# A feed-forward up-projection in seven block products in place of eight, with the sums made on GpSimd and VectorE

**Trace summary.** The page is one execution under the profiler, slowest core; times in us unless marked ns, Lnnn a source line. Parts: engine busy times, 40 slices in busy tenths (PEclk is TensorE's granted clock), DMA queues, the critical chain, the costliest instruction groups (busy, mean ns, idle before and its releaser), DMA issues.

```text
span 2610.0 us, 44201 instructions
## 1 busy us (share of the span) xinstructions
PE 2543.2 (97%) x16256; PEld 2259.6 (87%) x16256; DVE 1892.5 (73%) x3606; ACT 997.7 (38%) x2220; POOL 504.1 (19%) x440
## 2 busy tenths in 40 slices
PE   6999999999999999999999999989999999999998
PEld 3899889889899989989989988989888888888887
DVE  5688778878878877777777777785666666666666
ACT  6644744554474373355355345333400000000002
POOL 1001401311220130000000000000344444433330
PEclk9999999999999999999999999999999999999999
DMA  7221231132122123223113213232121111111111
GB/s 225 73 65 28 49 86 41 36 90 54 33 70 61 24 58 81 44 49 86 42 35 97 47 34 93 75 113 73 49 65 46 47 46 48 49 49 49 49 41 65
DMA packets 221703, 160.85 MB, mean 62 GB/s; under 512 B 24720, under 2 KB 204024, under 8 KB 221488
## 3 DMA queue, kind: packets, MB, share of 16 engines
q1 hardware_dynamic: 208592, 149.98, 19.8%
q0 software_dynamic: 12896, 8.05, 3.1%
HBM read 141.67 MB, written 16.33 MB: 61 GB/s over the span
## 4 chain that ended last, share of the span: by engine, by line
PE 79%; DVE 13%; ACT 6%; issue 1%; DMA 0%; SPq 0%; DVEq 0%; ACTq 0%
PE bank L180 32%; PE bank L172 21%; PE bank L2185 9%; PE bank L1250 2%; PE bank L1003 2%; PE bank L1256 2%; DVE sig L1083 2%; PE bank L1584 1%; PE bank L1599 1%; PE bank L1602 1%; PE bank L1600 1%; PE bank L1207 1%; PE bank L1750 1%; DVE rows_region L1092 1%; DVE sig L1081 1%
## 5 line engine op out<-in xcount | busy, mean ns | idle before, releaser
L172 PE MATMUL bank<-wB_hi,h_hi 128*128 128x256 f32 x1024 | 297.1, 290 | 0.5 <-ACT sig L1055 0.2
L172 PE MATMUL bank<-wA_hi,h_hi 128*128 128x256 f32 x1024 | 296.5, 290 | 1.0 <-ACT feat_region L1040 0.4
L172 PE MATMUL bank<-wB_lo,h_hi 128*128 128x256 f32 x1024 | 296.3, 289 | 0.0
L172 PE MATMUL bank<-wB_hi,h_lo 128*128 128x256 f32 x1024 | 295.7, 289 | 0.0
L172 PE MATMUL bank<-wA_lo,h_hi 128*128 128x256 f32 x1024 | 295.2, 288 | 0.0
L172 PE MATMUL bank<-wA_hi,h_lo 128*128 128x256 f32 x1024 | 295.0, 288 | 0.0
L180 PE MATMUL bank<-h_hi,wA_hi 128*128 128x512 f32 x672 | 266.0, 396 | 3.1 <-DVE feat_region L1016 1.9
L180 PE MATMUL bank<-h_hi,wB_lo 128*128 128x512 f32 x672 | 265.7, 395 | 0.0
L180 PE MATMUL bank<-h_hi,wA_lo 128*128 128x512 f32 x672 | 265.7, 395 | 0.0
L180 PE MATMUL bank<-h_hi,wB_hi 128*128 128x512 f32 x672 | 265.6, 395 | 0.0
L180 PE MATMUL bank<-h_lo,wA_hi 128*128 128x512 f32 x672 | 265.5, 395 | 0.0
(11 more groups left out here) (394 smaller groups left out, 6036.1 us busy)
## 6 DMA issues: line engine op xcount, KB each, us to landing
w_raw<-in_w_in_dram SPq DMA_DIRECT2D x96, 512.0 KB, 4.0
w_raw<-in_w_ffn_up_dram SPq DMA_DIRECT2D x44, 512.0 KB, 3.9
rows_region<-in_ada_w_dram SPq DMA_DIRECT2D x64, 256.0 KB, 2.8
w_raw<-in_w_ffn_down_dram SPq DMA_DIRECT2D x22, 512.0 KB, 3.5
ada<-in_ada_w_dram SPq DMA_DIRECT2D x8, 1024.0 KB, 14.1
conv_in<-row_scratch SPq DMA_DIRECT2D x16, 512.0 KB, 4.5
rows_region<-in_x_dram SPq DMA_DIRECT2D x8, 512.0 KB, 7.3
w_raw<-in_w_in_dram SPq DMA_DIRECT2D x16, 256.0 KB, 2.9
```

The lines of the kernel that those rows point to most:

```text
L172: mm = nc.tensor.matmul(bank[:, n_out:n_out + n1 - n0], (h_hi, h_lo)[hp][:, k, t * P:t * P + P], buf[wp][:, k, n0:n1], start=(s == 0), sto ...
```

**Starting point.**

- time, median of 3 runs: 2612.41 us (2610.66 to 2617.94)
- time of the profiled execution: 2611.76 us
- its span in the profile: 2610.0 us
- TensorE busy (PE): 97% of the span
- VectorE busy (DVE): 73%
- ScalarE busy (ACT): 38%
- GpSimd busy (POOL): 19%
- granted TensorE clock, mean: 0.997
- chain that ended last: PE 79%, DVE 13%, ACT 6% of the span

**Computes.**

```python
D_MODEL = 1024
SEQ = 1024
D_FF = 2816

def swiglu(h, w_up, w_down):
    gate, val = jnp.split(h @ w_up, 2, axis=-1)
    return (jax.nn.silu(gate) * val) @ w_down

def reference(...):
    ...
        h = rmsnorm(x, norm_ffn[l]) * (1.0 + sc_ffn) + sh_ffn
        x = x + gt_ffn * swiglu(h, w_ffn_up[l], w_ffn_down[l])
    return rmsnorm(x, norm_final)
```

**Change tried.** From the fourth group of 128 hidden columns on, the product of the up weights (gate and value rows, two halves of the inner dimension) with h (two halves of the inner dimension, two halves of the tokens) is computed by a form of Strassen's scheme with seven products of 12 matmuls. The first three groups stay as they were, with eight. GpSimd makes the sums of weight blocks for every group; VectorE and ScalarE make the four sums of blocks of h once, during the first four groups, in memory that is free by then. The results of the products are combined in two PSUM accumulations and in SBUF buffers (p1, u2, u3, p5), which ScalarE copies out of PSUM. The whole part goes by groups of 128 hidden columns now, down units included (3 matmuls each), with the first three products of a group ahead of the down units of the group before. The sigmoid is made by ScalarE in three passes (exp, ln, exp) in place of one pass there and an addition and a reciprocal on VectorE. Two loads of the adaLN weights share a semaphore now. The diff, cut to its core (lines that are taken out stand in the kernel above):

```diff
-    hid = [over(f"hid_{h}", [P, 2, S], F32R, at_byte["rows_region"] + n * 8192) for n, h in enumerate(("hi", "lo"))]
-    D_W = [over(f"wD_{h}", [P, 2, D], F32R, at_byte["rows_region"] + (4104 + n * 2048) * 4)
+    hid = [over(f"hid_{h}", [P, S], F32R, at_byte["rows_region"] + n * 4096) for n, h in enumerate(("hi", "lo"))]
+    D_W = [over(f"wD_{h}", [P, D], F32R, at_byte["rows_region"] + 8192 + n * 4096)
            for n, h in enumerate(("hi", "lo"))]
...
+    F_GROUPS = D_FF // P
+    PLAIN, SLOTS, KH = 3, 4, KT // 2
+    slots = [over(f"slot_{n}", [P, 2, KH, P], F32R, at_byte["wA_hi"] + n * 4096) for n in range(SLOTS)]
+    slots_raw = [over(f"slot_raw_{n}", [P, 2, KH, P], F32, at_byte["wA_hi"] + n * 4096) for n in range(SLOTS)]
+    h_raw = [over(f"h_raw_{p}", [P, KT, S], F32, at_byte[p]) for p in ("h_hi", "h_lo")]
+    d_raw = spare
+
...
+    p1_buf, u2_buf, u3_buf, p5_buf = (over(f"prod_{n}", [P, HALF], F32, HOLES[24 + n]) for n in range(4))
+    e_one = conv_flat[:, 1024:1024 + HALF]

+    def h_place(name, k):
+        return {"y11": (k, 0), "y12": (k, 1), "t1": (k, 1), "y21": (KH + k, 0), "y22": (KH + k, 1)}[name]
+
+    def h_block(name, part, k):
+        if name in sums:
+            return sums[name][part][k][:]
+        kk, half = h_place(name, k)
+        return (h_hi, h_lo)[part][:, kk, half * HALF:half * HALF + HALF]
+
...
+    W_D, W_PLAIN, W_SUMS = 3, 8, 19
+
+    def w_before(g):
+        return n_of(g, W_PLAIN + W_D, W_SUMS + W_D)
+
+    def slots_made(g):
+        return w_before(g) + (W_PLAIN if plain(g) else W_SUMS)
+
+    def d_made(g):
+        return slots_made(g) + W_D
+
+    def slot_made(g, n):
+        return w_before(g) + (2 * n + 2 if plain(g) else (2, 4, 8, 10, 15, 17, 19)[n])
+
+    def slot_read(n):
+        if n >= 4 * PLAIN:
+            return n + 1
+        g, m = divmod(n, 4)
+        return up_done(g, 4 if m >= 2 else 2 if g else 3)
+
...
     def ffn_pool(pool, step):
         own = Count(sem("w_split"))
+        tt = pool.tensor_tensor
+
+        def do(ins):
+            own.inc(ins)
+            own.wait(pool)
+
+        def slot_free(n):
+            if n >= SLOTS:
+                pool.wait_ge(sem("up"), slot_read(n - SLOTS))
+
+        def parts(n, raw):
+            hi, lo = slots[n % SLOTS][:, 0], slots[n % SLOTS][:, 1]
+            do(pool.tensor_copy(hi, raw))
+            do(tt(lo, raw, hi.bitcast(F32), ALU.subtract))
+
+        def low_of(n):
+            return slots_raw[n % SLOTS][:, 1]
+
         wait_unit(pool, unit_of("out", NT - 1, 2))
...
+        for g in range(F_GROUPS):
+            n = slot0(g)
+            x11, x12 = w_raw[:, 0, 0:KH], w_raw[:, 0, KH:KT]
+            x21, x22 = w_raw[:, 1, 0:KH], w_raw[:, 1, KH:KT]
+            pool.wait_ge(sem("w_in0"), 16 * (IN_ALL + 1 + g))
+            slot_free(n)
+            parts(n, x11)
+            slot_free(n + 1)
+            parts(n + 1, x12)
+            pool.wait_ge(sem("w_in1"), 16 * (IN_ALL + 1 + g))
+            if plain(g):
+                slot_free(n + 2)
+                parts(n + 2, x21)
+                slot_free(n + 3)
+                parts(n + 3, x22)
+            else:
+                s2, s1, s3, s4 = (low_of(n + m) for m in (2, 3, 4, 5))
+                slot_free(n + 3)
+                do(tt(s1, x21, x22, ALU.add))
+                do(tt(s2, s1, x11, ALU.subtract))
+                parts(n + 2, s2)
+                parts(n + 3, s1)
+                slot_free(n + 5)
+                do(tt(s3, x11, x21, ALU.subtract))
+                do(tt(s4, s3, x12, ALU.add))
+                do(tt(s4, s4, x22, ALU.subtract))
+                parts(n + 4, s3)
+                parts(n + 5, s4)
+                slot_free(n + 6)
+                parts(n + 6, x22)
+            pool.wait_ge(sem("d_in"), 16 * (g + 1))
+            if g == 0:
+                pool.wait_ge(sem("gates_in"), 16)
+                pool.wait_ge(sem("xt_up"), H0 + 2 * KT)
+            else:
+                pool.wait_ge(sem("down"), 2 * NT * g)
+            do(tt(d_raw, d_raw, gates_ffn, ALU.mult))
+            do(pool.tensor_copy(D_W[0][:], d_raw))
+            do(tt(D_W[1][:], d_raw, D_W[0][:].bitcast(F32), ALU.subtract))
 
     def ffn_pe(pe):
...
+        def product(bank, g, n, name, first, last):
+            pe.wait_ge(sem("w_split"), slot_made(g, n))
+            slot = slots[(slot0(g) + n) % SLOTS]
+            for k in range(KH):
+                if g == 0 and name in ("y12", "y22"):
+                    pe.wait_ge(sem("h_lo"), H1 + KT + (0 if name == "y12" else KH) + k + 1)
+                for s, (wp, hp) in enumerate(PASSES):
+                    mm = nc.tensor.matmul(bank[:], slot[:, wp, k], h_block(name, hp, k), start=(first and k == 0 and s == 0),
+                                          stop=(last and k == KH - 1 and s == 2), skip_group_check=True)
+            return mm
+
+        def plain_unit(bank, g, gv, half):
+            product(bank, g, 2 * gv, ("y11", "y12")[half], True, False)
+            product(bank, g, 2 * gv + 1, ("y21", "y22")[half], False, True).then_inc(sem("up"), 1)
+
+        def down(g):
+            pe.wait_ge(sem("w_split"), d_made(g))
+            pe.wait_ge(sem("hid_lo"), 2 * g + 2)
             for n in range(2 * NT):
                 t, half = n // 2, n % 2
...
+                if 2 * NT * g + n >= 4:
+                    pe.wait_ge(sem("down_read"), 2 * NT * g + n - 3)
+                for s, (wp, hp) in enumerate(PASSES):
+                    mm = nc.tensor.matmul(DOWN[n % 4][:], hid[hp][:, t * P:t * P + P],
+                                          D_W[wp][:, half * HALF:half * HALF + HALF], start=(s == 0), stop=(s == 2))
                 mm.then_inc(sem("down"), 1)
+
+        for u in range(2):
+            pe.wait_ge(sem(f"proj_read{u}"), (N_UNITS - u + 1) // 2)
+        pe.wait_ge(sem("h_lo"), H1 + KT)
+        plain_unit(UP[1], 0, 0, 0)
+        for q in range(4):
+            nrm_pe(pe, KT + q)
+        plain_unit(UP[0], 0, 1, 0)
+        for q in range(4, KT):
+            nrm_pe(pe, KT + q)
+        plain_unit(UP[2], 0, 0, 1)
+        plain_unit(UP[3], 0, 1, 1)
+        for g in range(1, PLAIN):
+            pe.wait_ge(sem("gate_taken"), 2 * g - 1)
+            plain_unit(UP[1], g, 0, 0)
+            pe.wait_ge(sem("gate_taken"), 2 * g)
+            plain_unit(UP[2], g, 0, 1)
+            down(g - 1)
+            pe.wait_ge(sem("hid_full"), 2 * g - 1)
+            plain_unit(UP[3], g, 1, 1)
+            pe.wait_ge(sem("hid_full"), 2 * g)
+            plain_unit(UP[0], g, 1, 0)
+        for g in range(PLAIN, F_GROUPS):
+            a, q = UP[0 if g % 2 == 0 else 3], 4 * (g - PLAIN)
+
+            def add(bank, n, name, first, last):
+                product(bank, g, n, name, first, last).then_inc(sem("up"), 1)
+
+            pe.wait_ge(sem("hid_full"), 2 * g - 1 if g == PLAIN else 2 * (g - 1))
+            add(a, 0, "y11", True, False)
+            pe.wait_ge(sem("gate_taken"), 2 * g - 1)
+            add(UP[1], 1, "y21", True, True)
+            pe.wait_ge(sem("taken"), q + 1)
+            pe.wait_ge(sem("h_lo"), H_DONE + T2_NO)
+            add(a, 2, "t2", False, False)
+            down(g - 1)
+            pe.wait_ge(sem("gate_taken"), 2 * g)
+            pe.wait_ge(sem("h_lo"), H_DONE + T1_NO)
+            add(UP[2], 3, "t1", True, False)
+            pe.wait_ge(sem("taken"), q + 2)
+            add(a, 4, "t3", False, False)
+            pe.wait_ge(sem("taken"), q + 3)
+            add(UP[2], 5, "y22", False, True)
+            pe.wait_ge(sem("taken"), q + 4)
+            add(a, 6, "t4", False, True)
+        down(F_GROUPS - 1)
 
     def ffn_act(act, step):
         A = nc.scalar.activation
+
+        def sigmoid(src):
+            step(A(e_one, src, ACT.Exp, scale=-1.0))
+            step(A(e_one, e_one, ACT.Ln, bias=1.0))
+            step(A(e_one, e_one, ACT.Exp, scale=-1.0), "gate_exp")
+
+        def hid_high(g):
+            if g:
+                act.wait_ge(sem("down"), 2 * NT * g)
+            for n, (half, src) in enumerate(((1, u2_buf), (0, p1_buf))):
+                act.wait_ge(sem("hid_full"), 2 * g + n + 1)
+                step(A(hid[0][:, half * HALF:half * HALF + HALF], src[:], ACT.Copy), "hid_hi")
+
+        def sum_high(name, no):
+            act.wait_ge(sem("h_full"), H_FULL + no)
+            for k in range(KH):
+                step(A(h_block(name, 0, k), h_tmp(name, 1, k), ACT.Copy), "h_hi" if k == KH - 1 else None)
+
         norm_act(act, step, NT - 1)
         for n in range(KT, 2 * KT):
             nrm_hi(act, step, n)
...
+        for g in range(PLAIN):
+            act.wait_ge(sem("up"), up_done(g, 1))
+            if g:
+                act.wait_ge(sem("gate_taken"), 2 * g)
+            sigmoid(UP[1][:])
+            act.wait_ge(sem("up"), up_done(g, 2 if g else 3))
+            act.wait_ge(sem("gate_taken"), 2 * g + 1)
+            sigmoid(UP[2][:])
+            hid_high(g)
+            if g == 0:
+                sum_high("t3", T3_NO)
```

(175 more changed lines are left out.)

3 lines of the change are left out of this document (1 added, 2 removed).

**Effect.** Run time went up by 1.2%.

The changed kernel takes 2645.68 us (median, 2642.77 to 2648.34) beside 2612.41 us of before (2610.66 to 2617.94): ratio 1.0124, 95% interval 1.0112 to 1.0137. It is 33 us slower. The profiled execution took 2648.34 us with a span of 2646.5 us.

A forecast was written before the change was run, and what follows sets the result against it. TensorE was taken to bound the feed-forward part; 2612 - 52 (matmuls) + 38 (repeated wait) + 23 + 5 (sums of h) + 10 (end) = 2636 us. The forecast given was 2634 us, range 2602 to 2662.

The forecast's parts named there:

- the three terms: Costs set against the saved matmuls: sums of h (23 and 5 us), wait in 18 groups (38 us), end (10 us).
- the repeated wait: Before P2 in 18 groups: the copy into p1_buf comes late, about 2 us each, some 38 us.
- TensorE bounds, and 2.74 us per group are saved: Feed-forward part: TensorE always busy; seven products for eight save 2.74 us in each of 19 groups, 52 us.
- The sums of h hold back the down-projection: First Strassen group: 28 VectorE steps precede its first adds, over 20 us, 11 hidden: about 23 us; 5 us around two groups before.
- the copy that the forecast named: ScalarE's copy of P0 into p1_buf, for which P2 waits: done 7.3 us after P6, where 5.3 is wanted.
- the forecast's way to the other side: Strongest counter-case: GpSimd's pieces miss the hidden chain, the repeated wait is nil, time 2598 us; faster by over 0.3%: chance 0.2.
- The case that was forecast: After P6 GpSimd starts its sums just as VectorE's SBUF steps come; copy 7.3 us after P6, about 2 us wait.
- Such a clash holds VectorE's steps that read SBUF alone: Hidden chain: a 0.69 us VectorE step meeting a GpSimd tensor_tensor ends only after it (2.57 us); GpSimd's next cast stretches too.
- The adds of the down-projection, twice as many, just keep up: Down-projection: adds of 0.69 us double to 352, yet just keep up with three matmuls (0.70 us) per bank.
- The end costs 10 us: Kernel end: last hidden chain uncovered, last 48 matmuls (11 us) shorter than VectorE's adds and norms (19 us): about 10 us.
- the one-off part: Sums of h, made once: about 23 us at the first Strassen group and 5 us around the two groups before.

**Why the prediction was right, and where only its total was.**

The main cause: the change takes 52 us of matmuls off TensorE (228 of 0.229 us), and hands VectorE, ScalarE and GpSimd work that TensorE waits for, worth 85 us. The largest part is the sums of blocks of h, made once by VectorE and ScalarE in the first four groups: with these left out, and GpSimd and VectorE starting in the same order as in the changed kernel, the time falls from 2645.7 to 2601.6 us, which is 0.5% under the kernel before. The bill: 2612.4 - 52.2 for the matmuls + 44.1 for the sums of h + 20.5 for the wait in every later group (31.37 less 30.23 us, 18 times) + 13.3 at the end = 2638.1 us. Of the 7.6 us that are left, 3.6 are lost in the first groups with or without the sums of h, where the adds of the down-projection start late (34.25 us for 32.98 and 32.56 for 30.23). Most of the rest is a later start of the feed-forward part, of which more below.

That the time came out inside the forecast range is in part luck: the errors of the three terms nearly cancel, and the repeated wait hangs on an order of two instructions that a margin of 0.01 us decides. With the other order and the same work the kernel took 2691.3 us, outside the range of 2602 to 2662. The direction and the mechanisms did not hang on it.

- **TensorE bounds, and 2.74 us per group are saved.** Right. With the weight sums left out the later groups run at 439 matmuls in 100 us, 30.23 us each, where the kernel before takes 32.98.
- **The sums of h hold back the down-projection: 23 us at the first Strassen group, 5 us in the two groups before.** The mechanism was right and the second size was wrong. At the first Strassen group TensorE waited 15.2 + 6.9 + 1.4 = 23.4 us, partly at another place than forecast: already at its third product, for the low part of the sum t2. In the two groups before it waited 9.6 and 5.8 us, three times the forecast, which gives no working for its 5 us. Behind the 12 steps of the first sum (1907.8 to 1918.8 us) come ScalarE's four casts (to 1921.5), and on the same engine two sigmoids of three passes, each with a product on VectorE behind it, so that the first add started at 1927.1 us, with the banks full since about 1918. The waits are 38.8 us together. The rest of the 44 us went with the clock, which no term had: the granted clock was 0.56 in the 10 us in which TensorE stood still, and the first matmuls after it start 0.43 us apart in place of 0.23.
- **P2, the third product of a group (with t2), waits about 2 us in each of 18 groups because VectorE's SBUF steps meet GpSimd's sums: 38 us.** The clash was right, the order and with it the size was not. The forecast let GpSimd start first. In the changed kernel VectorE's product starts 0.01 us ahead of it, its chain loses less, and the wait is 1.1 us: 20.5 us in all. And what P2 waits for last is GpSimd's slot (two sums, a cast and a subtraction, stretched to 6.2 us), not the copy that the forecast named, which ends 0.4 us earlier. With the weight sums left out the kernel took 2618.9 us, 26.8 less, and the wait was gone; the forecast's way to the other side, 2598 us with this wait at nil, fell short by the terms that were too small. The case that was forecast does exist: with P6, the last product of a group, reading a block of h in place of the sum t4, GpSimd gets ahead by 0.06 us, and the copy that was forecast 7.3 us behind P6 ends 7.7 us behind the start of GpSimd's first sum, which follows P6 (5.8 us in the changed kernel). P2 waits 2.4 us, near the 2 us of the forecast. But the clock drops each time, which no term had, so a group takes 34.1 us, 3.9 more than its matmuls need, and the kernel 2691 us.
- **Such a clash holds VectorE's steps that read SBUF alone, and not the adds from PSUM.** Right: 16 adds took 11.52 us, 0.69 us each, while GpSimd made sums, casts and subtractions at its usual 1.29 us, and products of two SBUF tiles took up to 1.67 us. The Trainium skill says the same (SBUF — State Buffer, "SBUF: two separate sides"): a VectorE operation with two SBUF inputs and a GpSimd operation that reads SBUF take the shared ports as an exclusive lock, and whichever starts first has them for the whole instruction. The trace agrees, nearly to the size: first by 0.06 us with a sum of 1.28 us, GpSimd costs VectorE 1.08 us (1.77 for 0.69); first by 0.01 us with a product of 0.69 us, VectorE costs GpSimd 0.54 us (1.83 for 1.29). What was left of the earlier instruction was 1.22 and 0.68 us.
- **The adds of the down-projection, twice as many, just keep up.** True in the later groups of the changed kernel, where TensorE has no wait for them. Not as a rule: with eight products in all groups and the same regrouping the kernel took 2653.9 us. The adds start late there, and they come 0.72 us apart (16 in 11.51 us) against 0.68 us for three matmuls, where the forecast set 0.69 against 0.70; so they never catch up. Seven products gain 8 us against eight in the same grouping, with all their own costs paid.
- **The end costs 10 us.** Close: from the start of the last up matmul to the end it is 33.8 us with 48 matmuls left, where it was 31.5 us with 96; 48 matmuls are 11.0 us, so 13.3 us.
- **The feed-forward part starts when it did.** No term had it otherwise. In the profiled execution its first matmul comes 5.3 us later (1875.3 for 1870.0 us), and waits 2.6 us for GpSimd's slot, but in the kernel before it also waited, 1.9 us for VectorE. In the other kernels, which are the same up to there and have the same wait, it comes at 1870.6 to 1873.9 us. By 1868 us TensorE had started 13056 matmuls in the kernel before and in the two of these that were earliest, and 13024 in the profiled execution of the changed kernel, whose granted clock was lower near the start. So most of the 5.3 us differs from one execution to the next, and this execution was 2.7 us above the median of its kernel.

The sum of the forecast, 2636 us, was 10 us low: the one-off part was 16 us too small (28 for 44), the end 3 us too small (10 for 13), the repeated wait 17.5 us too large (38 for 20.5), and about 8 us were in no term. The figure that was given, 2634 us, is 2 us under that sum, for which the prediction gives no reason.

**What to carry to other kernels.**

When a change moves work from the engine that bounds the kernel to others, follow the whole chain that this engine waits for, through every other engine in turn, and not the steps of one of them alone. Add the preparations that are made once: here 56 steps of 0.7 us and more on VectorE and 16 on ScalarE ate most of a 52 us gain. When a suspected cost is left out and the time doesn't move, read the trace before the cost is called nothing: here it showed the cost gone and another one come, and one tiny instruction more showed both. Where two engines clash and start within a tenth of a microsecond of each other, fix their order on purpose; here the kernel was 46 us faster with VectorE first.

**What the runs showed of the hardware.**

- Who starts first in a clash of VectorE and GpSimd, by 0.01 to 0.09 us, is repeated in nearly every group and is worth 46 to 48 us here. A 128x1 memset of 0.10 us ahead of GpSimd's sum turned it.
- Waits of 1.1 us per group left the granted clock at 1.00; waits of 2.4 us were each followed by a stretch in which matmuls started 0.43 us apart (granted clock 0.58 in a window of 4 us around it). In such groups 1.4 us of wait more made the group 2.8 us longer.
- The twelve matmuls of P6 took 2.80 us with t4 as moving data and 2.72 us with the block y22, and the order of the two engines turned with it. Why the tile matters isn't settled by these runs.
